# Convolution weights loaded instead of built, a tap on ScalarE, one product per LayerNorm sum, modulation weights reordered

### What does this kernel compute?

```python
def layer(x, c, ...):
    mod = (jax.nn.silu(c) @ w_ada + b_ada)[:, None, :]
    sh1, sc1, gt1, sh2, sc2, gt2 = jnp.split(mod, 6, axis=-1)
    h = rms_norm(x, g_mix_pre) * (1 + sc1) + sh1
    u_pool, h_b, bg, cg, a_c, b_c = jnp.split(h @ w_in, list(o), axis=-1)
    y_a, new_pool = pool_mixer(u_pool, past_pool, pos0, pool_w, pool_scale)
    z_b = cg * h_b
    conv_b, new_sconv = causal_dwconv(z_b, past_sconv, sconv_w)      # 3 taps
    y_b = bg * conv_b
    glu = a_c * jax.nn.sigmoid(b_c)
    conv_c, new_cconv = causal_dwconv(glu, past_cconv, cconv_w)      # 31 taps
    y_c = jax.nn.silu(layer_norm(conv_c + cconv_b, cln_g, cln_b))    # over 384 channels
    mix = jnp.concatenate([y_a, y_b, y_c], axis=-1) @ w_out
    x = x + gt1 * rms_norm(mix, g_mix_post)
    h = rms_norm(x, g_ffn_pre) * (1 + sc2) + sh2
    up_c, new_ffn = causal_dwconv(h @ w_up, past_ffn, ffn_conv_w)    # 3 taps
    gate, val = jnp.split(up_c, 2, axis=-1)
    return x + gt2 * rms_norm((jax.nn.silu(gate) * val) @ w_down, g_ffn_post), ...
```

### Which lines change?

1. `CW` is made on the host (`cconv_cw`, 96x32 values a partition) and loaded by GpSimd's queue, once for each unit, at the 17th w_up block of the step before; the DVE operation that built it, its identity and GpSimd's iota go.
2. The 3-tap convolution's first tap goes from DVE to ScalarE, with two accumulators `CA` instead of one, and DVE's order of chunks changes.
3. LayerNorm's three chunks are added up on DVE (`VS`, `VQS`), and each sum over channels is one product instead of three. These products stand inside the first w_down row, at k = 18. The swish comes ahead of the eviction of the second w_down row, and small activations (`warm`) call for the tables of Ln and Silu.
4. The convolution operand's factor 0.5 moves to the eviction (`scale=0.5`).
5. The modulation's blocks are placed by a table: six blocks of layer 0 go from the mixer of step -1 to its end (`turn`), and those of layers 2 and 3 are spread over three steps each.
6. The second piece of x and the decode tokens are loaded after the DMA work of step -1.

```diff
+    place(0, *[("start",)] * 6, *[("mix", -1)] * 2, *[("turn", -1)] * 6, ("up", 0, 0), ("up", 0, 1))
+    place(1, *[("up", 0, j) for j in (3, 7, 11, 15, 19)], *[("mix", 0)] * 3, ("down", 0, 0), ("down", 0, 1),
+          *[("up", 1, j) for j in (0, 2, 4, 6, 8, 10)])
+    for l in (2, 3):
+        t0 = 2 * l - 3
+        place(l, ("up", t0, 14), ("up", t0, 18), *[("mix", t0)] * 2, ("down", t0, 0), ("down", t0, 1),
+              *[("up", t0 + 1, j) for j in (3, 8, 13, 18)], ("mix", t0 + 1), ("down", t0 + 1, 0),
+              *[("up", t0 + 2, j) for j in (0, 3, 6, 9)])
...
-                pe.wait_ge(dve_done, ("cw", l, q))
+                pe.wait_ge(cw_in, ("cw", l, q))
...
-                pe.wait_ge(act_done, ("vb", l, q, 2, seg))
-                group(("ln1", l, q, seg), seg, 3, lambda k: ones_f, lambda k: VB[:, k, o:o + n])
-                pe.wait_ge(act_done, ("vq", l, q, 2, seg))
-                group(("ln2", l, q, seg), seg, 3, lambda k: ones_f, lambda k: VQ[:, k, o:o + n])
+                pe.wait_ge(dve_done, ("vs", l, q, 2, seg))
+                group(("ln1", l, q, seg), seg, 1, lambda k: ones_f, lambda k: VS[:, o:o + n])
+                pe.wait_ge(dve_done, ("vqs", l, q, 2, seg))
+                group(("ln2", l, q, seg), seg, 1, lambda k: ones_f, lambda k: VQS[:, o:o + n])
...
-                row("wd", 1, F, 0, NPAIR, AA)
-            if M:
+                row("wd", 1, F, 0, NPAIR, AA, lambda k: layer_sums(M) if M and k == 18 else None)
+            elif M:
                 layer_sums(M)
...
+            def first_tap(c):
+                Z, Zs = ZB[c % 2]
...
+                    run(dst, Z[:, 0:NPC] if seg == "p" else Zs[:, :, 0:4], AF.Identity, scale=pcol(l, "sconv_w", c)
...
             for c in range(3):
                 gate("hb", 3 + c, c, AF.Copy)
+                if c:
+                    first_tap(c - 1)
+            first_tap(2)
...
             if M:
+                warm(AF.Ln)
                 layer_root(M)
+                warm(AF.Silu)
+                swish(M)
+                warm(AF.Ln)
             if F:
                 row(F, 1, 1, FF)
             if M:
-                swish(M)
...
-        def taps(l, q):
-            o = PO["cconv_w"]
-            v.tensor_tensor(out=CW, in0=eye32.unsqueeze(1).to_broadcast([128, 96, 32]),
-                            in1=PT[:, l, o:o + 96].unsqueeze(2).to_broadcast([128, 96, 32]), op=ALU.mult
...
+            for c in (1, 2):
+                for seg in segs:
+                    o, n = (0, NPC) if seg == "p" else (NPC, NS)
+                    for of, to, made, name in ((VB, VS, "vb", "vs"), (VQ, VQS, "vq", "vqs")):
...
+                        v.tensor_tensor(out=to[:, o:o + n], in0=of[:, 0, o:o + n] if c == 1 else to[:, o:o + n], in1=of[:, c, o:o + n],
...
+        def load_taps(u):
+            nc.gpsimd.dma_start(out=cw_flat, in_=cw_d[u[0]]).then_inc(cw_in.inc(("cw", *u)), 16)
...
+            if key[0] == "wu" and key[3] == 16 and key[1:3] != UNITS[-1]:
...
+                load_taps(UNITS[t + 1])
...
         load_x(0)
-        load_x(1)
-        nc.sync.dma_start(out=X[1]["sall"], in_=xs_d.rearrange("p (k n) -> p k n", k=KC)).then_inc(xs_in.inc(("xs",)), 16)
         for t in range(-1, len(UNITS)):
             beside(t, unit(t), unit(t + 1), unit(t - 1))
+            if t == -1:
+                load_x(1)
+                nc.sync.dma_start(out=X[1]["sall"], in_=xs_d.rearrange("p (k n) -> p k n", k=KC)).then_inc(xs_in.inc(("xs",)), 16)
```

More of the change, by code:

```diff
@@ L1 @@
+import itertools
 import numpy as np
@@ L235, in program @@
     GATE = [at(vq_lo + i * NCOL, NCOL) for i in range(2)]
-    CA = at(vq_lo + 2 * NCOL, NCOL)
+    CA = [at(vq_lo + 2 * NCOL, NCOL), at(up_lo + pw_, NCOL)]
     r_hi = top[0]
+    VS = at(up_lo + 3 * NCOL, NCOL)
+    VQS = at(z_lo + 2 * zw_, NCOL)
+    assert 4 * NCOL <= 3 * pw_ and NCOL <= 3 * (HC + NPC) // 2
     MX = chunks(r_lo, KC, F32)
@@ L307, in plan_mod, with place, ada @@
         wplan.append((("ada", l, blk), wada_d[l, blk], KC, 384, ("mod", l, blk)))
[L311 to L332, removed]
+    ada_at = {}
+    def place(l, *places):
+        for b, at_ in enumerate(places):
+            ada_at.setdefault(at_, []).append((l, b))
+    place(0, *[("start",)] * 6, *[("mix", -1)] * 2, *[("turn", -1)] * 6, ("up", 0, 0), ("up", 0, 1))
[6 more added lines that the diff above has]
+              *[("up", t0 + 2, j) for j in (0, 3, 6, 9)])
+    def ada(*at_):
+        return ada_at.get(at_, [])
     def unit(t):
@@ L339, in plan_down @@
             wplan.append((("wd", *u, mo), wdn_d[u[0], mo], NPAIR, 128, ("o1", *u, mo, segs_of(u[1])[-1])))
-    for blk in range(6):
-        plan_mod(0, blk)
+    for b in ada("start"):
+        plan_mod(*b)
     for t in range(-1, len(UNITS)):
@@ L347, in program @@
                 wplan.append((("wu", *F, j), wup_d[F[0], j], KC, 256, ("u", *F, j, 1, segs_of(F[1])[-1])))
-                if ada_up(t, j):
-                    plan_mod(*ada_up(t, j))
+                for b in ada("up", t, j):
+                    plan_mod(*b)
         if M:
@@ L353, in program @@
                 wplan.append(((name, *M), win_d[name][M[0]], KC, n, (name, *M, n // 128 - 1, seg)))
-        MIX_ADA = [b for i in range(4) for b in ada_mix(t, i)] if M else []
-        for b in MIX_ADA:
+        for b in ada("mix", t):
             plan_mod(*b)
@@ L358, in program @@
             plan_down(F, range(2))
-        for b in ada_down(t, 0):
+        for b in ada("down", t, 0):
             plan_mod(*b)
@@ L363, in program @@
                 wplan.append((("wo", *M, mo), wout_d[M[0], mo], KC, 128, ("o0", *M, mo, seg)))
+        for b in ada("turn", t):
+            plan_mod(*b)
         if F:
             plan_down(F, range(2, 5))
-            for b in ada_down(t, 1):
+            for b in ada("down", t, 1):
                 plan_mod(*b)
@@ L502, in up_proj @@
                     stat_s((*M, "pre0"))
-                if ada_up(t, j):
-                    mod_block(*ada_up(t, j))
+                for b in ada("up", t, j):
+                    mod_block(*b)
         def mix_in(t, M):
@@ L526, in mix_in @@
                 project("bg", c)
-            for i in range(4):
-                for b in ada_mix(t, i):
-                    mod_block(*b)
+            for b in ada("mix", t):
+                mod_block(*b)
             for c in range(3):
-                pe.wait_ge(dve_done, ("cw", l, q))
+                pe.wait_ge(cw_in, ("cw", l, q))
                 for seg in segs:
@@ L640, in beside @@
                 stat_s(pre1)
+                for b in ada("turn", t):
+                    mod_block(*b)
         pe.wait_ge(dve_done, ("ones",))
-        for blk in range(6):
-            mod_block(0, blk)
+        for b in ada("start"):
+            mod_block(*b)
         for c in range(KC):
@@ L653, in run, with warm @@
             return nc.scalar.activation(out=out, in_=in_, func=func, **kw)
+        warmed = itertools.count()
+        def warm(func):
+            i = next(warmed) % 16
+            run(HOT[:, i:i + 1], ones_f[:, 0:1], func)
         def square_free(n, seg, k):
@@ L835, in mix_in @@
                         run(UPx[1][:, :, HP:HP + 4], by4(ring.of[g][:, 0:NS]), AF.Copy).then_inc(act_done.inc(("free", g)), 1)
+            def first_tap(c):
+                Z, Zs = ZB[c % 2]
+                if c == 2:
+                    act.wait_ge(dve_done, ("cat", l, q, 2, segs[-1]))
+                for seg in segs:
+                    act.wait_ge(dve_done, ("z" if seg == "p" else "zs", l, q, c))
+                    dst = CA[c % 2][:, 0:NPC] if seg == "p" else by4(CA[c % 2][:, NPC:NCOL])
+                    run(dst, Z[:, 0:NPC] if seg == "p" else Zs[:, :, 0:4], AF.Identity, scale=pcol(l, "sconv_w", c)
+                        ).then_inc(act_done.inc(("ca0", l, q, c, seg)), 1)
+                if not last:
+                    run(HALO_S[l][:, c, :], Z[:, NPC:NPC + HS], AF.Copy).then_inc(act_done.inc(("halo_s", l, q, c)), 1)
+            last = q == NPIECE - 1
             for c in range(3):
                 gate("hb", 3 + c, c, AF.Copy)
+                if c:
+                    first_tap(c - 1)
+            first_tap(2)
             act.wait_ge(dve_done, ("cat", l, q, 4, segs[-1]))
@@ L844, in mix_in @@
                     act.wait_ge(pe_done, g)
-                    run(VB[:, c, o:o + n], ring.of[g][:, 0:n], AF.Identity, bias=pcol(l, "cconv_b", c)
+                    run(VB[:, c, o:o + n], ring.of[g][:, 0:n], AF.Identity, scale=0.5, bias=pcol(l, "cconv_b", c)
                         ).then_inc(act_done.inc(("vb", l, q, c, seg)), 1)
@@ L1051, in mod_finish @@
                 gate(0, "g_mix_post")
+            if part == 2:
                 scale_shift(1, "g_ffn_pre")
-            if part == 2:
+            if part == 3:
                 gate(1, "g_ffn_post")
@@ L1166, in mix_in, with gated @@
                     dve_done.made[("up_read", l, q, ch)] = dve_done.value
-            for c in range(3):
```

(68 more changed lines are left out.)

39 lines of the change are left out of this document (14 added, 25 removed).

### What does the profiler show before the change?

One profiled execution on the slowest core, in us unless ns is written; L12 is line 12 of the kernel. 1 busy time (PEld: TensorE's weight loads), 2 busy tenths in 40 slices (PEclk: granted clock), 3 DMA queues, 4 the chain that ended last, 5 costly groups with the idle time before them and its releaser, 6 DMA issues.

```text
span 3796.5 us, 58445 instructions; the slowest of 8 cores (3772.9 to 3796.5 us)
## 1 busy us (share of the span) xinstructions
PE 3152.5 (83%) x18936; PEld 1433.7 (38%) x18936; DVE 2310.2 (61%) x3866; ACT 2168.4 (57%) x4735; POOL 611.8 (16%) x1143
## 2 busy tenths in 40 slices
PE   3577888978898788988897798987989878897896
PEld 1233343433343343433343344433434334443343
DVE  2275483845848376684837569293773938748384
ACT  1273564826566374655656276573866638566383
POOL 1121121202111120212111021120212102021020
PEclk9788999989999899999998899998999989999998
DMA  9789897979979797978978488685877758787594
GB/s 169 122 137 153 133 164 128 158 126 164 169 118 163 128 167 127 149 122 146 161 115 158 97 132 142 110 129 103 129 133 116 127 108 123 124 127 128 104 148 98
DMA packets 223433, 508.34 MB, mean 134 GB/s; under 512 B 28704, under 2 KB 70304, under 8 KB 223008
## 3 DMA queue, kind: packets, MB, share of 16 engines
q0 software_dynamic: 164640, 435.33, 73.5%
q1 hardware_dynamic: 58496, 69.27, 7.0%
HBM read 918.61 MB, written 25.48 MB: 249 GB/s over the span
## 4 chain that ended last, share of the span: by engine, by line
PE 39%; DMA 21%; DVE 14%; ACT 13%; issue 10%; SPq 1%; DVEq 0%; ACTq 0%; POOL 0%; POOLq 0%
PE psum L432 36%; ACT arena L653 12%; DVE arena L1283 6%; DMA gated_rows<-arena 5%; DMA arena<-w_down 5%; DMA arena<-gated_rows 3%; DMA arena<-w_up 3%; DVE arena L1291 2%; DMA arena<-w_ada 2%; ACT L653 2%; PE psum L440 2%; PE psum L544 1%; DVE arena L983 1%; DMA arena<-xp 1%; SPq L1422 1%
## 5 line engine op out<-in xcount | busy, mean ns | idle before, releaser
L432 PE MATMUL psum<-arena 128*128 128x512 bf16 (+2 forms) x14840 | 2910.2, 355 | 367.2 <-ACT arena L653 232.8
L432 PEld LDWEIGHTS psum<-arena 128*128 128x128 bf16 (+1 forms) x14840 | 1289.8, 101 | 1938.2 <-issue 687.5
L1283 DVE SCALAR_TENSOR_TENSOR arena<-arena 128x512 f32<-128x512 bf16 x1760 | 1082.1, 654 | 232.5 <-ACT arena L653 161.5
L653 ACT ACTIVATE arena<-psum,arena 128x512 f32<-128x512 f32 (+2 forms) x1236 | 813.7, 692 | 558.7 <-PE psum L432 286.3
L653 ACT ACTIVATE arena<-psum 128x512 bf16<-128x512 f32 (+5 forms) x1792 | 833.4, 540 | 524.2 <-PE psum L432 312.2
L653 ACT ACTIVATE arena<-arena 128x4 bf16<-128x4 bf16 (+8 forms) x1609 | 793.7, 575 | 403.8 <-DVE arena L1283 158.1
L1410 POOL DMA_DIRECT2D arena<-w_up x704 | 377.8, 538 | 1207.8 <-PE psum L432 925.5
L983 DVE TENSOR_TENSOR arena<-arena 128x1024 f32<-128x1024 f32 x128 | 156.2, 1220 | 514.5 <-ACT arena L653 514.5
L1291 DVE TENSOR_TENSOR arena<-arena 128x512 bf16<-128x512 f32 (+1 forms) x352 | 245.5, 701 | 26.8 <-ACT arena L653 26.8
L951 DVE TENSOR_TENSOR arena<-arena 128x1024 f32<-128x1024 f32 x128 | 155.0, 1222 | 142.8 <-ACT arena L653 142.8
L1414 POOL DMA_DIRECT2D arena<-w_out x128 | 68.8, 538 | 906.3 <-PE psum L432 547.9
(11 more groups left out here) (76 smaller groups left out, 634.0 us busy)
## 6 DMA issues: line engine op xcount, KB each, us to landing
arena<-w_up POOLq DMA_DIRECT2D x704, 256.0 KB, 6.6
arena<-w_down POOLq DMA_DIRECT2D x128, 704.0 KB, 13.9
arena<-w_ada POOLq DMA_DIRECT2D x64, 768.0 KB, 15.8
arena<-w_out POOLq DMA_DIRECT2D x128, 256.0 KB, 5.3
arena<-gated_rows SPq DMA_DIRECT2D x144, 135.0 KB, 7.6
arena<-w_in_gb POOLq DMA_DIRECT2D x16, 768.0 KB, 8.9
arena<-w_in_ga POOLq DMA_DIRECT2D x16, 768.0 KB, 9.1
arena<-w_in_hb POOLq DMA_DIRECT2D x16, 768.0 KB, 9.7
```

What stands on the lines that cost most here:

```text
L432: ins = nc.tensor.matmul(out[:, 0:ncols(seg)], lhsT=lhs(k), rhs=rhs(k), start=(k == 0), stop=(k == nk - 1))
L653: return nc.scalar.activation(out=out, in_=in_, func=func, **kw)
L1283: v.scalar_tensor_tensor(out=dst, in0=U[:, gv, kk:kk + NPC] if seg == "p" else Us[:, gv, :, kk:kk + 4], scalar=wk, in1=dst, op0=ALU.mult, ...
```

### How long did it take before?

| what | value |
|---|---|
| median time, three runs | 3772.61 us |
| the profiled execution's own time | 3797.58 us |
| its span, slowest core (core 4 is shown) | 3796.5 us |
| PE busy | 3152.5 us, 83% |
| DVE busy | 2310.2 us, 61% |
| ACT busy | 2168.4 us, 57% |
| HBM read, written | 918.61 MB, 25.48 MB |
| DMA, mean | 134 GB/s |
| GB/s from 0 to 40 us | 196 |
| PE, f32 matmuls 128x512 of L432 (LayerNorm's sums) | 192 passes, 85.3 us busy |
| PE waits for w_ada | 108.5 us, 22 waits |
| PE waits for gated_rows | 56.6 us, 13 waits |
| PE waits for w_up, w_down, w_in_bg | 10.1, 25.1, 20.7 us |
| ACT table loads | 98, 125.7 us |
| one building of `CW` on DVE (L1009) | 3.35 us |
| one add 128x512 f32 on DVE (L1248) | about 0.69 us |

### What was predicted before the run?

PE was taken to set the pace, though not alone, so its waits count; DMA was busy 0.91 of the time. The sum 3772.6 - 90 + 32 - 22 - 8 - 5 = 3679.6 was rounded up to 3685 us, range 3645 to 3735.

### What happened to the run time?

New time over old: 0.9733, so faster.

The kernel after the change takes 3671.07 us (median) against 3772.61 us: a ratio of 0.9733, 95% interval 0.9716 to 0.9750, or 101 us less. Ratios, and times not called a median, leave out runs in which the cores of one die show a lower granted clock. The profiled execution of after took 3670.05 us; that of before, 3797.58 us, was 25 us above its own median, so the total difference between these two traces comes out about 25 us larger than the change.

A forecast was written before the change was run, and what follows sets the result against it.

The forecast's parts named there:

- the main term: PE's turns between two units: the swish ends some 6 us sooner, so 15 turns give 90 us.
- the added loads: DMA: each unit loads 0.79 MB more, 5.3 us; 2 us of weight waits in each of 16 units, 32 us back.
- The turn: PE between two units: of 8.4 us of LayerNorm product and wait about 6 go, 90 us over 15 turns.
- The slow matmuls behind the wait: PE, after idling 4.84 us for ScalarE's last swish: the next matmuls run cold for about 1.7 us.
- Tables asked for ahead: ScalarE in the turn: the swish's table is loaded, 1.28 us, while ScalarE would wait; within the 90 us.
- Building the weights and the first tap off PE's path: DVE: the operand built there (3.35 us) and the first taps are worth nearly nothing by themselves.
- The start: PE's waits at the start: six modulation blocks moved later save about 22 us, the second x piece loaded later 8 us.
- Thinner modulation later: Modulation after the start, spread more thinly: saves 5 us.
- The strongest way to slower: DMA at 0.91 is the true limit: all 85 us of loads show, only 30 us won: 3828 us; slower 0.05.

### Why was the prediction right, and where its terms were off?

The forecast was 3685 us in a range of 3645 to 3735 us; 3671.07 us came. **The main cause is the LayerNorm turn**, the stretch of PE from the end of a mixer's convolution to the first product of w_out. The LayerNorm part of the change is one f32 product for each sum instead of three, placed inside the first w_down row, with adds on DVE, and the swish ahead of an eviction. Added to the kernel before by itself, it gives a ratio of 0.9699 (0.9660 to 0.9737); taken out of the kernel after, it leaves 1.0018 (0.9984 to 1.0052); the whole change gives 0.9733. In a turn shown in both traces PE had 58 matmuls and then waited 4.84 us for the last swish; it now has 50 and waits 2.94 us, and the first matmul of w_out comes 15.6 us after the convolution instead of 20.3 us. There are 15 such turns, and before, all of them had a wait of 4.25 to 5.94 us; now they have 1.9 to 3.2 us.

The mechanism of the main term was right. That the total came within 14 us of the forecast is in part luck: a gain of about 30 us outside the turns was not counted, and the 32 us counted back for the added loads were matched by a loss of 27 us that no run ties to them.

- **The turn, forecast at 90 us: right.** The 15 turns shrank from 323.7 to 238.5 us in sum. With ScalarE's order alone put back they took 274.4 us, so about 49 us come from the single products, their adds on DVE and their earlier place, and 36 us from the swish that no longer waits for an eviction, with its tables asked for ahead. The f32 passes cost about what was forecast: at the start of the run four take 1.96 us where twelve took 5.39 us.
- **The slow matmuls behind the wait, named as 1.7 us a turn but not counted as a gain: missed.** The LayerNorm part also shortens the time outside the start and the turns, by 29 us when added alone (3073.6 to 3044.3 us) and by 36 us when the kernel without it is set against the kernel after (3107.6 to 3071.7 us). Added alone, it leaves PE's waits there almost the same (429 and 423 us); what shrinks is the time in which PE works, by 23 us. In the second pair PE's work there shrinks by 15 us; this pair does not use the trace of before, which ran 25 us above its median. Behind a wait of 4.2 us or more, as in every turn before, the first eight w_out products took 2.7 to 3.6 us (turns without decode tokens); now they often take 1.89 us. The clock granted in the 7 us from the first w_out product rose from 0.71 to 0.89 with the LayerNorm part alone, and to 0.91 in the whole change. With the swish behind the eviction again it was 0.72, the turns were 36 us longer and the rest 18 us. By the times that order is worth 61 of the 107 us that the LayerNorm part brings.
- **Tables asked for ahead, counted as part of the 90 us: of little weight in the turn looked at.** The load of Ln (1429.29 us) hides behind nothing there, because ScalarE itself is late, and that of Silu (1432.05 us) hides 0.8 us. Over 15 turns that would be 12 us, an estimate from this one turn; no run takes the requests out alone. The Trainium skill (ScalarE: Activation LUTs, "What ACT_TABLE_LOAD costs") gives about 1283 ns for the load and about 1380 ns more for a drain at each switch. The trace agrees with the first figure (1.28 us in every row) and shows no drain: the activation before the load ends at 1429.27, the load runs from 1429.29 to 1430.57, and the next activation starts at 1430.58. The measurement decides.
- **Building the weights and the first tap off PE's path: right.** With the weights built on DVE again PE ended 7.4 us earlier, not later; with the tap and the modulation of layers 2 and 3 back, 5.6 us later. The freed DVE carries no gain that shows.
- **The added loads, forecast at 32 us back over 16 units (one layer of one piece of the prompt each): not borne out.** With the loads gone again PE's end came only 7.4 us earlier, all of it at the start; the time outside start and turns stayed the same (3072.1 against 3071.7 us). A loss near the forecast size is there, but no run ties it to the loads: the parts of the change other than LayerNorm make the time outside start and turns 27 us longer (3044.3 to 3071.7 us). It shows as PE waiting for gated_rows, the convolution's input that comes back from HBM: 51.1 us with the LayerNorm part alone, 92.5 us in the whole change. Without the added loads this wait falls to 70.1 us, with the tap and the modulation put back to 60.0 us, but each time other waits grow and the 27 us do not come back; nor do they with the start put back (3067.0 us). What no run put back by itself is the new order of DVE's chunks with two accumulators, the halo copies on ScalarE and the factor 0.5 at the eviction; whether these cost the 27 us, or several parts share them, stays open.
- **The start, forecast at 22 + 8 us: right in kind, 8 us too small.** The start is the time to the run's first w_out product. With it put back alone it took 157.5 us instead of 119.4 us, and the other parts changed by 4.7 us or less. By the ratio the kernel was then only 15 us slower (0.9773, 0.9707 to 0.9839), which is too uncertain to confirm the 38 us. Of the 31 us of waits for six modulation blocks 7 us were left. The first block, with the second piece of x loaded later, was to come 8 us sooner; it came at 20.6 us instead of 26.5 us (mean of the cores), and with the loads of x and the blocks put back at 23.4 us.
- **Thinner modulation later, forecast at 5 us: not seen.** With it and the first tap put back PE ended 5.6 us later, which is less than two traces can tell apart.
- **The strongest way to slower, DMA as the true limit at a share of 0.91: it fell.** After the change the engines move 154 instead of 149 GB/s at a share of 0.92 and the units are shorter.

So two gains stand against a loss. LayerNorm brings 107 to 114 us by the times, the start 38 us in the trace, and some 27 us are lost between the turns. All the parts other than LayerNorm are together worth next to nothing: 0.9733 with them, 0.9699 without, intervals that overlap. On one chip the LayerNorm part alone took 3678 to 3689 us, and the kernel after without the tap and the modulation of layers 2 and 3 took 3675 and 3680 us.

### What carries over to other kernels?

Where the matrix engine waits for the end of a chain over three engines, look at what stands in the queue of each engine ahead of the chain's next step: here an eviction that nobody needed yet delayed the swish. Moving it, with the tables asked for ahead, was worth 61 us of time. That is more than the 36 us by which the turns shrank, as PE also ran at a higher granted clock behind the shorter wait. A wait of the matrix engine can so cost more than its length; look at the rows behind it too. Adding chunks on an idle vector engine and making one f32 product of the sum paid here, where the adds end before the matrix engine comes to it. Take a bundle of changes apart in both directions, one part alone on the old kernel and the same part out of the new one: a gain of 38 us at the start and a loss of 27 us elsewhere looked like nothing in the total.

### What did the runs show of the hardware?

One f32 product of 128x512 cost 0.98 us (1.96 us for two; 0.90 us each in the row of six), a bf16 one about 0.22 us (1.89 us for eight, with the last one's latency in it). The eight bf16 products behind a wait for ScalarE took longer where the wait was longer. Over all cores and the turns without decode tokens of after, they took 1.89 us each time behind waits of 1.9 us, 1.89 to 3.5 us behind waits of 2.35 us and 1.89 to 3.5 us behind waits of 2.9 us; behind the waits of 4.2 us or more before the change they took 2.7 to 3.6 us. The granted clock in the 7 us from the first of them was 0.71 before and 0.91 after. Two waits in after:

```profile
1234.74 1.89 PE L436 MATMUL psum<-arena 128*128 128x512 bf16 x8 [2.35 <-ACT arena L658]
...
1629.45 3.22 PE L436 MATMUL psum<-arena 128*128 128x512 bf16 x8 [2.94 <-ACT arena L658]
```

In the first a modulation product stood in front of the wait (PE, 1231.63 us, 0.76 us), in the second none did. As even waits of one length were followed by both durations, the length of the wait alone does not decide it, and no run separates the two. The mean granted clock of the cores was 0.934 to 0.941 before and 0.944 to 0.948 after.
